# A mixture-of-experts router: two experts found by two masked searches, or by the instructions for a row's eight largest values and their places

## Chip, cores and metric

One core of a Trainium2 chip, the others idle. The metric is the time of one execution on the device in microseconds (us), lower is better. All data are float32.

## The reference

Two layers of a decoder trunk on 256 tokens of width 1024. A layer has three token mixers in parallel (forgetting attention, dilated attention, a Mamba-2 scan), cross-attention into 256 memory tokens, and a mixture of 32 SwiGLU experts of width 512, of which each token takes two. The part that matters here is the router:

```python
g_logits = (xt @ wg) + bg                       # 4 groups
g_sel = argmax(g_logits)                        # one group per token
e_logits = ((xt @ we) + be).reshape(T, 4, 8)
e_in = take_along_axis(e_logits, g_sel)         # its 8 experts
top_v, top_i = lax.top_k(e_in, 2)               # the two experts of the token
gates = softmax(top_v) * softmax(g_logits)[g_sel]
eid = g_sel * 8 + top_i
# then y[token] += gate * (silu(x @ w1[e]) * (x @ w3[e])) @ w2[e]
```

## The kernel before, in words

The kernel is written by hand for each engine, with semaphores between the engines. Tokens lie in two tiles (t = 0, 1) of 128. A layer first does its dense part (projections, mixers, cross-attention), then the router, then the experts in eight quads of four (`quad`, q = 0 to 7).

**Weights.** The experts' weights, 201 MB a layer, are read by SyncE's queue (SP) in units of 2 MB, twelve a quad, into a ring of six places (`ring`); a place is loaded again when PE has used it. Of the first quad's units some lie in buffers that the dense part has left (`ahead`, `conv_mem`, `fox_ssd`, `keys_values`, `proj_ht`, half a unit in `dqt_sco`), so the whole first quad but half a unit is asked for ahead of the router's end. That last half unit and everything behind it wait for a ring place that PE must free by the first quad's products.

**The router** runs once per layer. PE makes the logits of a tile, 36 columns (`logits`). DVE takes them, scaled and with the bias (`take_logits`, L1424), chooses the group (`choose_group`: maximum L1415, ties L1416, lowest place L1417, mask L1430, masked expert logits `em` L1431) and then the experts. A choice of one expert, `choose_expert`, is again maximum, ties times falling numbers, maximum of these, and a comparison that gives a one-hot of 32 (L1415, L1416, L1417, L1437). Between the two choices `without_first` takes the first expert out of the row (L1440). `known` adds the two one-hots (L1443). PE then makes each token's rank in its expert's list by products with a triangle of ones, and the number of tokens of each expert (`rank`, `total`); DVE multiplies (`rank_of`, L1449) and compares with place numbers, which gives the selection matrix of the first quad (`select_tile`, L1051). PE gathers the tokens with it (`gather` in its `quad`), DVE scales what was gathered (L1078), and the first unit's products start.

The order on each engine is the order in the code. `link` makes DVE wait on its own semaphore until the instruction ahead is done, so that nearly every router instruction starts when the last has finished. `dve.sem_inc` is a step of its own on DVE's sequencer. The semaphore `chosen_ready` tells PE of choices: in a layer it goes up behind tile 0's sum, behind each one-hot of tile 1, and behind tile 1's sum. While PE waits for these it runs idle products of 256 columns (`idle_products`), whose results nobody reads; `N_IDLE` says how many at the three places. Each float32 product appears in the trace as two records, so four idle products are x8.

The tiles of these steps are views: the logits `lg` and the selection lie in `proj_ht`; `ties`, `em`, `oh` (one-hots), `gates`, `chosen` and `rank` in `Y`, maxima and gates in `rt`. PE's products are all on L1528, its transposes on L1535, and `bank` is a PSUM bank. `ring_load` (L599), `head_loads` (L627, L635) and `dense_load` issue the loads. Behind the router, `shifts`, two exponentials on ScalarE (ACT) and `gates_and_passes` make the gates while PE already multiplies.

Of the kernel before, what the change touches and what calls it, by code (L numbers as in the profile page):

```python
# [8 lines left out]
F32 = mybir.dt.float32  # L9
I32 = mybir.dt.int32  # L10
ALU = mybir.AluOpType
ACT = mybir.ActivationFunctionType
AX = mybir.AxisListType

P = 128
# [29 lines left out]
for _n, _w in (("ident", P), ("tri", 3 * P), ("causal", 2 * P), ("dilated", 3 * P), ("cos", NT * 8),  # L45
               ("sin", NT * 8), ("pair", 2), ("slots", CAP), ("caps", 8), ("down", NE)):
    CONST[_n] = (_o, _w)
    _o += _w
# [162 lines left out]
V_MOE = 1  # L211
N_IDLE = (4, 4, 2)
G_X, G_MEM, G_2 = 0, 1, 2
# [25 lines left out]
def trunk(nc, a, out):  # L239
    with ExitStack() as ctx:  # L240
        def sb(name, shape, dt=F32):
            return ctx.enter_context(nc.sbuf_tensor(name, shape, dt))
# [42 lines left out]
        negA = sb("negA", [P, SH])  # L285
        rt = sb("rt", [P, NT, 8])
        passes = sb("passes", [P, 2])
        passes_i = sb("passes_i", [P, DEPTH + 1], I32)
# [70 lines left out]
        gates, chosen, rank = view(Yf, 768, NT, NE), view(Yf, 832, NT, NE), view(Yf, 896, NT, NE)  # L359
        chosen_flat = view(Yf, 832, NT * NE)  # L360
        PT = view(Yf, 0, 2, 2 * S)

# [96 lines left out]
        e_shift, e_exp = sem("e_shift", 1), sem("e_exp", 1)  # L459
        chosen_ready, sel_begun = sem("chosen_ready", 2 + NT), sem("sel_begun", 1)  # L460
        places_set = [sem(f"places_set{l}") for l in range(DEPTH)]
# [19 lines left out]
        def bk(l, job):  # L481
            return bank[PLACE[l, job][0]]
# [514 lines left out]
        def _(dve):  # L997
# [107 lines left out]
            for l in range(DEPTH):  # L1105
# [303 lines left out]
                g_gate, e21, p1, p2 = rt[:, :, 3:4], rt[:, :, 4:5], rt[:, :, 5:6], rt[:, :, 6:7]  # L1409
                top = rt[:, :, 7:8]  # L1410

                def first_of(t, src, n, most):

                    tmp = ties[:, t, 0:n]
                    link(v.tensor_reduce(most, src, AX.X, ALU.max))  # L1415
                    link(v.scalar_tensor_tensor(tmp, src, most, c_("down")[:, 0:n], ALU.is_equal, ALU.mult))  # L1416
                    link(v.tensor_reduce(top[:, t], tmp, AX.X, ALU.max))  # L1417
                    return tmp

# [8 lines left out]
                def choose_group(t):  # L1428
                    tmp = first_of(t, lg[:, t, 0:NG], NG, rt[:, t, 0:1])
                    link(v.tensor_tensor(rg[:, t, 2, :], top[:, t].to_broadcast([P, NG]), tmp, ALU.is_gt))  # L1430
                    link(v.scalar_tensor_tensor(em[:, t, :].rearrange("p (g e) -> p g e", g=NG),  # L1431
                                                rg[:, t, 2, :].unsqueeze(2).to_broadcast([P, NG, EPG]), -BIG,
                                                lg[:, t, NG:].rearrange("p (g e) -> p g e", g=NG), ALU.mult, ALU.add))

                def choose_expert(t, k):
                    tmp = first_of(t, em[:, t, :], NE, rt[:, t, 1 + k:2 + k])
                    return v.tensor_tensor(oh[:, k, t], tmp, top[:, t].to_broadcast([P, NE]), ALU.is_equal)  # L1437

                def without_first(t):
                    link(v.scalar_tensor_tensor(em[:, t, :], oh[:, 0, t], -BIG, em[:, t, :], ALU.mult, ALU.add))  # L1440

# [12 lines left out]
                choose_group(0)  # L1454
                link(choose_expert(0, 0))
                without_first(0)
                link(choose_expert(0, 1))
                known(0)
                take_logits(1)
                choose_group(1)  # L1460
                link(choose_expert(1, 0))
                dve.sem_inc(chosen_ready, 1)
                without_first(1)
                link(choose_expert(1, 1))
                dve.sem_inc(chosen_ready, 1)
# [5 lines left out]
                def shifts():  # L1471
                    v.tensor_tensor(rg[:, :, 1, :], lg[:, :, 0:NG], rt[:, :, 0:1].to_broadcast([P, NT, NG]), ALU.subtract
                                    ).then_inc(g_shift, 1)
                    v.tensor_tensor(e21, rt[:, :, 2:3], rt[:, :, 1:2], ALU.subtract).then_inc(e_shift, 1)

# [50 lines left out]
        def _(pe):  # L1526
# [172 lines left out]
            for l in range(DEPTH):  # L1699
# [321 lines left out]
                idle_products(("rank", 1), N_IDLE[1])  # L2021
                mm(bk(l, ("rank", 1))[:, 0:NE], ones, chosen[:, 0, :], stop=False)
                for k in range(2):
                    if k == 1:
                        idle_products(("total",), N_IDLE[2])
                    pe.wait_ge(chosen_ready, at(chosen_ready, l, 2 + k))
                    last = mm(bk(l, ("rank", 1))[:, 0:NE], tri[:, 0:P], oh[:, k, 1], start=False, stop=k == 1)
                last.then_inc(filled(l, ("rank", 1)), 1)
                job = ("total",)
                pe.wait_ge(chosen_ready, at(chosen_ready, l, 2 + NT))  # L2030
                for t in range(NT):
# [15 lines left out]
def constants():  # L2047
# [26 lines left out]
    put("caps", (np.arange(8) * CAP)[None, :])  # L2074
    put("down", (NE - np.arange(NE))[None, :])
    return con
# [59 lines left out]
```

## Time and profile before

| | us |
|---|---|
| median of three runs | 1405.57 |
| lowest, highest | 1405.39, 1405.90 |
| the profiled execution | 1405.9 |
| its span, first to last instruction | 1404.1 |
| PE busy, of the span | 1146.6 (82%) |
| DVE busy | 330.8 (24%) |
| ACT busy | 199.0 (14%) |
| POOL busy | 45.9 (3%) |
| mean granted TensorE clock | 0.922 of full speed |
| read from HBM | 475.92 MB, 340 GB/s over the span |

Each line but the first two is of one profiled execution. Busy time of PE counts matmuls that overlap, so it doesn't say how near PE is to its peak. The layers follow one another: dense part to about 283 us, router, experts to about 737; then the dense part of layer 1 to about 965, its router, and experts to the end. The line numbers in the profile are those of the kernel before.

### The profile page before, as it was taken

What the parts mean: (1) busy time and instruction counts of PE and PEld (TensorE: products, weight loads), DVE (VectorE), ACT (ScalarE), POOL (GpSimd) and SP (SyncE); (2) the same over time, 40 slices, a digit from 0 to 9 for tenths busy, and PEclk for the clock granted to TensorE, in tenths of its full rate; (3) what the DMA queues carried; (4) which work ended last, traced back from release to release, by engine and by line L of the source; (5) the groups of instructions that cost most, each with busy time, mean ns of one, the idle gap of its engine ahead of it and who ended that gap; (6) DMA issues with size and microseconds to landing.
All of it is one profiled execution on the core that took longest, in us unless ns stands there. A gap on an engine that the chain in (4) does not pass through costs nothing.

```text
span 1404.1 us, 14437 instructions
## 1 busy us (share of the span) xinstructions
PE 1146.6 (82%) x5946; PEld 540.5 (38%) x5946; DVE 330.8 (24%) x867; ACT 199.0 (14%) x460; POOL 45.9 (3%) x87
## 2 busy tenths in 40 slices
PE   8999999997869687587859999999967756666565
PEld 5775455552323232222315786466312212122121
DVE  2216544142121110110102286233211101101011
ACT  3024413210101000000002252231000000000000
POOL 1111001000000000000000200100000000000000
PEclk9999999999989798888979999999997988888888
DMA  9563274389999999999998344545999999999997
GB/s 388 218 240 120 100 284 156 150 318 427 432 430 431 430 429 431 429 430 432 429 430 337 128 180 163 224 183 207 424 431 429 431 431 428 431 430 432 429 431 332
DMA packets 36021, 477.99 MB, mean 340 GB/s; under 512 B 4374, under 2 KB 4846, under 8 KB 6254
## 3 DMA queue, kind: packets, MB, share of 16 engines
q1 hardware_dynamic: 35031, 475.25, 81.5%
q10 hardware_dynamic: 919, 1.74, 0.3%
q8 instruction: 51, 0.84, 0.2%
q14 instruction: 20, 0.16, 0.0%
HBM read 475.92 MB, written 1.05 MB: 340 GB/s over the span
## 4 chain that ended last, share of the span: by engine, by line
PE 50%; DMA 43%; DVE 4%; issue 1%; ACT 1%; POOL 0%; DVEq 0%; SPq 0%; ACTq 0%; POOLq 0%
PE bank L1528 48%; DMA ring<-experts 43%; PE bank L1535 2%; DVE fox_ssd L1262 0%; DVE proj_ht L1090 0%; DVE X L1100 0%; DMA con<-const 0%; DVE proj_ht L1014 0%; DVE Y L1416 0%; DVE Y L1353 0%; DVE Y L1348 0%; ACT proj_ht L794 0%; DVE keys_values L1019 0%; DVE dqt_sco L1352 0%; DVE rt L1417 0%
## 5 line engine op out<-in xcount | busy, mean ns | idle before, releaser
L1528 PE MATMUL bank<-ring,proj_ht 128*32 128x512 f32 (+3 forms) x3376 | 575.2, 668 | 202.3 <-DMA ring<-experts 190.1
L1528 PEld LDWEIGHTS bank<-ring,proj_ht 128*32 128x32 f32 (+1 forms) x3376 | 182.3, 130 | 529.7 <-DMA ring<-experts 264.5
L1100 DVE TENSOR_TENSOR X<-X,bank 128x512 f32<-128x512 f32 x64 | 44.0, 687 | 305.1 <-PE bank L1528 305.1
L1528 PE MATMUL bank<-ring,H 128*128 128x512 f32 x256 | 112.5, 593 | 0.0
L1528 PE MATMUL bank<-proj_ht,H 128*128 128x128 f32 x512 | 73.2, 295 | 22.9 <-DVE proj_ht L1045 16.7
L1528 PEld LDWEIGHTS bank<-proj_ht,H 128*128 128x128 f32 x512 | 64.2, 201 | 59.9 <-issue 32.8
L1090 DVE SCALAR_TENSOR_TENSOR proj_ht<-Y,bank 128x512 f32<-128x512 f32 x16 | 17.1, 1066 | 260.6 <-PE bank L1528 260.6
L1528 PE MATMUL bank<-fox_ssd,proj_ht 128*128 128x512 f32 (+1 forms) x160 | 68.1, 635 | 3.5 <-ACT fox_ssd L798 2.2
L1528 PEld LDWEIGHTS bank<-ring,H 128*128 128x128 f32 x256 | 48.0, 190 | 55.8 <-issue 55.0
L1528 PE MATMUL bank<-ahead,conv_mem 128*128 128x512 f32 x128 | 59.9, 624 | 1.8 <-DVE keys_values L1019 1.8
L1528 PE MATMUL bank<-ring,conv_mem 128*128 128x512 f32 x128 | 56.5, 594 | 0.0
L1528 PE MATMUL bank<-proj_ht,ring 128*128 128x256 f32 x256 | 56.1, 380 | 0.0
L1078 DVE TENSOR_TENSOR proj_ht<-bank,g 128x256 f32<-128x256 f32 x64 | 27.1, 425 | 114.3 <-PE bank L1528 114.3
L1528 PEld LDWEIGHTS bank<-proj_ht,ring 128*128 128x128 f32 x256 | 48.5, 190 | 6.5
L787 ACT ACTIVATE Y<-bank 128x512 f32<-128x512 f32 x16 | 9.6, 597 | 275.7 <-PE bank L1528 263.7
L798 ACT COPY fox_ssd<-bank 128x512 f32<-128x512 f32 x32 | 18.7, 585 | 194.1 <-PE bank L1528 194.1
L789 ACT COPY proj_ht<-bank 128x256 f32<-128x256 f32 x16 | 6.0, 372 | 277.6 <-PE bank L1646 277.6
L1528 PEld LDWEIGHTS bank<-fox_ssd,proj_ht 128*128 128x128 f32 (+1 forms) x160 | 25.8, 188 | 48.5 <-issue 40.3
L1528 PEld LDWEIGHTS bank<-ahead,conv_mem 128*128 128x128 f32 x128 | 24.9, 200 | 32.7 <-issue 32.7
L1528 PEld LDWEIGHTS bank<-ring,conv_mem 128*128 128x128 f32 x128 | 23.8, 190 | 27.4 <-issue 27.3
L761 ACT ACTIVATE proj_ht<-bank,ss 128x512 f32<-128x512 f32 (+2 forms) x32 | 18.5, 581 | 109.5 <-PE bank L1528 109.5
L1367 DVE TENSOR_TENSOR X<-X,bank 128x512 f32<-128x512 f32 x16 | 11.0, 688 | 84.1 <-PE bank L1528 84.1
(214 smaller groups left out, 769.2 us busy)
## 6 DMA issues: line engine op xcount, KB each, us to landing
ring<-experts SPq DMA_DIRECT2D x178, 2048.0 KB, 25.5
ring<-dense SPq DMA_DIRECT2D x24, 2048.0 KB, 8.1
ahead<-dense SPq DMA_DIRECT2D x4, 2048.0 KB, 23.9
ring<-dense SPq DMA_DIRECT2D x6, 1024.0 KB, 17.6
ahead<-experts SPq DMA_DIRECT2D x3, 2048.0 KB, 13.1
conv_mem<-experts SPq DMA_DIRECT2D x3, 2048.0 KB, 17.4
fox_ssd<-experts SPq DMA_DIRECT2D x2, 2048.0 KB, 10.6
keys_values<-experts SPq DMA_DIRECT2D x2, 2048.0 KB, 8.1
```

The costliest lines, as they stand in the source:

```text
L761: nc.scalar.activation(dst, src, ACT.Copy, scale=scale).then_inc(read(l, job), 1)
L787: nc.scalar.activation(SIGM, bank[B_UP[0]][:, :], ACT.Tanh, scale=0.5).then_inc(s.up_tanh, 1)
L789: nc.scalar.copy(SELT, bank[B_SELT][:, 0:S]).then_inc(s.SELT_ready, 1)
L798: nc.scalar.copy(YS[:, c * 512:(c + 1) * 512], bank[B_DOWN[c]][:, :]).then_inc(s.YS_ready, 1)
L1078: v.tensor_tensor(XG[:, 2 * i:2 * i + 2, :], view(bank[B_GATH[i % 2]], i // 2 * 2 * P, 2, P), bc(my_gain[:, 2 * i:2 * i + 2], 2, P), ALU.m ...
L1090: v.scalar_tensor_tensor(HID, SIGM.rearrange("p (q c) -> p c q", c=4), 0.5, bank[B_UP[1]][:, :].rearrange("p (q c) -> p c q", c=4), ALU.mu ...
L1100: v.tensor_tensor(x, x, bank[scatter_bank(s, q, i)][:, :], ALU.add).then_inc(s.x_added, 1)
L1367: v.tensor_tensor(x, x, bk(l, job)[:, :], ALU.add).then_inc(read(l, job), 1)
L1528: return nc.tensor.matmul(dst, lhsT, rhs, start=start, stop=stop)
L1535: last = nc.tensor.transpose(bk(l, job)[0:src.shape[1], i * P:i * P + src.shape[0]], src, ident[0:src.shape[0], 0:src.shape[0]])
```

## The change

The two searches for an expert are replaced, per tile, by three instructions (`choose_experts`): `max`, which gives the eight largest values of a row of 32 in order; `max_index`, which gives the places of eight values in the row, as unsigned integers; and one comparison of the first two places, each repeated 32 times, with the numbers 0 to 31, which gives both one-hots (2x32 elements). `choose_group` keeps its own search over four, with a shorter row of falling numbers. The two semaphore steps for tile 1's one-hots become one behind both. PE runs its two rank products with them one right behind the other, and the idle products go from 4, 4, 2 to 2, 3. The difference of the two largest values is read from the new tile `best` (in `Y`), and `best_at` is a new buffer of integers. The constants have four columns more.

```diff
--- before.py
+++ after.py
@@ -8,6 +8,7 @@
 
 F32 = mybir.dt.float32
 I32 = mybir.dt.int32
+U32 = mybir.dt.uint32
 ALU = mybir.AluOpType
 ACT = mybir.ActivationFunctionType
 AX = mybir.AxisListType
@@ -43,7 +44,7 @@
 CONST = {}
 _o = 0
 for _n, _w in (("ident", P), ("tri", 3 * P), ("causal", 2 * P), ("dilated", 3 * P), ("cos", NT * 8),
-               ("sin", NT * 8), ("pair", 2), ("slots", CAP), ("caps", 8), ("down", NE)):
+               ("sin", NT * 8), ("pair", 2), ("slots", CAP), ("caps", 8), ("down", NG), ("expert", NE)):
     CONST[_n] = (_o, _w)
     _o += _w
 CONST_W = _o
@@ -209,7 +210,8 @@
 N_PARAMS = 3
 
 V_MOE = 1
-N_IDLE = (4, 4, 2)
+N_IDLE = (2, 3)
+TOP = 8
 G_X, G_MEM, G_2 = 0, 1, 2
 
 
@@ -284,6 +286,7 @@
         CUM = sb("CUM", [P, NT, 12])
         negA = sb("negA", [P, SH])
         rt = sb("rt", [P, NT, 8])
+        best_at = sb("best_at", [P, NT, TOP], U32)
         passes = sb("passes", [P, 2])
         passes_i = sb("passes_i", [P, DEPTH + 1], I32)
         over = sb("over", [P, 8])
@@ -358,6 +361,7 @@
         oh = view(Yf, 640, 2, NT, NE)
         gates, chosen, rank = view(Yf, 768, NT, NE), view(Yf, 832, NT, NE), view(Yf, 896, NT, NE)
         chosen_flat = view(Yf, 832, NT * NE)
+        best = view(Yf, 960, NT, TOP)
         PT = view(Yf, 0, 2, 2 * S)
 
         XP = [view((sq, dqt_flat)[n // 4], n % 4 * S, S) for n in range(2 * XH)]
@@ -457,7 +461,7 @@
         xprobs = sem("xprobs", 2 * XH)
         g_shift, g_exp = sem("g_shift", 1), sem("g_exp", 1)
         e_shift, e_exp = sem("e_shift", 1), sem("e_exp", 1)
-        chosen_ready, sel_begun = sem("chosen_ready", 2 + NT), sem("sel_begun", 1)
+        chosen_ready, sel_begun = sem("chosen_ready", 1 + NT), sem("sel_begun", 1)
         places_set = [sem(f"places_set{l}") for l in range(DEPTH)]
         x_out = sem("x_out")
         half_set = sem("half_set")
@@ -1407,15 +1411,6 @@
 
                 bias, w = view(row, ROWS["router_bg"][0], NG + NE), NG + NE
                 g_gate, e21, p1, p2 = rt[:, :, 3:4], rt[:, :, 4:5], rt[:, :, 5:6], rt[:, :, 6:7]
-                top = rt[:, :, 7:8]
-
-                def first_of(t, src, n, most):
-
-                    tmp = ties[:, t, 0:n]
-                    link(v.tensor_reduce(most, src, AX.X, ALU.max))
-                    link(v.scalar_tensor_tensor(tmp, src, most, c_("down")[:, 0:n], ALU.is_equal, ALU.mult))
-                    link(v.tensor_reduce(top[:, t], tmp, AX.X, ALU.max))
-                    return tmp
 
                 def take_logits(t):
                     job = ("router", t)
@@ -1426,18 +1421,22 @@
                     dve.sem_inc(read(l, job), 1)
 
                 def choose_group(t):
-                    tmp = first_of(t, lg[:, t, 0:NG], NG, rt[:, t, 0:1])
-                    link(v.tensor_tensor(rg[:, t, 2, :], top[:, t].to_broadcast([P, NG]), tmp, ALU.is_gt))
+
+                    logits, tmp, most, top = lg[:, t, 0:NG], ties[:, t, 0:NG], rt[:, t, 0:1], rt[:, t, 7:8]
+                    link(v.tensor_reduce(most, logits, AX.X, ALU.max))
+                    link(v.scalar_tensor_tensor(tmp, logits, most, c_("down"), ALU.is_equal, ALU.mult))
+                    link(v.tensor_reduce(top, tmp, AX.X, ALU.max))
+                    link(v.tensor_tensor(rg[:, t, 2, :], top.to_broadcast([P, NG]), tmp, ALU.is_gt))
                     link(v.scalar_tensor_tensor(em[:, t, :].rearrange("p (g e) -> p g e", g=NG),
                                                 rg[:, t, 2, :].unsqueeze(2).to_broadcast([P, NG, EPG]), -BIG,
                                                 lg[:, t, NG:].rearrange("p (g e) -> p g e", g=NG), ALU.mult, ALU.add))
 
-                def choose_expert(t, k):
-                    tmp = first_of(t, em[:, t, :], NE, rt[:, t, 1 + k:2 + k])
-                    return v.tensor_tensor(oh[:, k, t], tmp, top[:, t].to_broadcast([P, NE]), ALU.is_equal)
-
-                def without_first(t):
-                    link(v.scalar_tensor_tensor(em[:, t, :], oh[:, 0, t], -BIG, em[:, t, :], ALU.mult, ALU.add))
+                def choose_experts(t):
+
+                    link(v.max(best[:, t, :], em[:, t, :]))
+                    link(v.max_index(best_at[:, t, :], best[:, t, :], em[:, t, :]))
+                    link(v.tensor_tensor(oh[:, :, t, :], c_("expert").unsqueeze(1).to_broadcast([P, 2, NE]),
+                                         best_at[:, t, 0:2].unsqueeze(2).to_broadcast([P, 2, NE]), ALU.is_equal))
 
                 def known(t):
                     link(v.tensor_tensor(chosen[:, t, :], oh[:, 0, t], oh[:, 1, t], ALU.add))
@@ -1452,16 +1451,11 @@
                 take_logits(0)
                 transposed_x("xT", g3[:, l, :], 1)
                 choose_group(0)
-                link(choose_expert(0, 0))
-                without_first(0)
-                link(choose_expert(0, 1))
+                choose_experts(0)
                 known(0)
                 take_logits(1)
                 choose_group(1)
-                link(choose_expert(1, 0))
-                dve.sem_inc(chosen_ready, 1)
-                without_first(1)
-                link(choose_expert(1, 1))
+                choose_experts(1)
                 dve.sem_inc(chosen_ready, 1)
                 known(1)
                 rank_of(0)
@@ -1471,7 +1465,7 @@
                 def shifts():
                     v.tensor_tensor(rg[:, :, 1, :], lg[:, :, 0:NG], rt[:, :, 0:1].to_broadcast([P, NT, NG]), ALU.subtract
                                     ).then_inc(g_shift, 1)
-                    v.tensor_tensor(e21, rt[:, :, 2:3], rt[:, :, 1:2], ALU.subtract).then_inc(e_shift, 1)
+                    v.tensor_tensor(e21, best[:, :, 1:2], best[:, :, 0:1], ALU.subtract).then_inc(e_shift, 1)
 
                 def next_memory():
 
@@ -2020,14 +2014,12 @@
                 mm(bk(l, ("rank", 0))[:, 0:NE], tri[:, 0:P], chosen[:, 0, :]).then_inc(filled(l, ("rank", 0)), 1)
                 idle_products(("rank", 1), N_IDLE[1])
                 mm(bk(l, ("rank", 1))[:, 0:NE], ones, chosen[:, 0, :], stop=False)
+                pe.wait_ge(chosen_ready, at(chosen_ready, l, 2))
                 for k in range(2):
-                    if k == 1:
-                        idle_products(("total",), N_IDLE[2])
-                    pe.wait_ge(chosen_ready, at(chosen_ready, l, 2 + k))
                     last = mm(bk(l, ("rank", 1))[:, 0:NE], tri[:, 0:P], oh[:, k, 1], start=False, stop=k == 1)
                 last.then_inc(filled(l, ("rank", 1)), 1)
                 job = ("total",)
-                pe.wait_ge(chosen_ready, at(chosen_ready, l, 2 + NT))
+                pe.wait_ge(chosen_ready, at(chosen_ready, l, 1 + NT))
                 for t in range(NT):
                     last = mm(bk(l, job)[:, 0:NE], ones, chosen[:, t, :], start=t == 0, stop=t == NT - 1)
                 last.then_inc(filled(l, job), 1)
@@ -2072,7 +2064,8 @@
     put("pair", p % 32 == np.arange(2)[None, :])
     put("slots", np.arange(CAP)[None, :] + 1)
     put("caps", (np.arange(8) * CAP)[None, :])
-    put("down", (NE - np.arange(NE))[None, :])
+    put("down", (NG - np.arange(NG))[None, :])
+    put("expert", np.arange(NE)[None, :])
     return con
```

On DVE, in the router of a layer, behind the group's choice of tile 0 and up to the logits of tile 1 (`Y` holds `em`, `ties`, `oh`, `best` and `chosen`; `rt` the maxima). Before:

```order
L1431 SCALAR_TENSOR_TENSOR Y<-rg,proj_ht 128x32
L1415 TENSOR_REDUCE rt<-Y 128x1
L1416 SCALAR_TENSOR_TENSOR Y<-Y,rt,con 128x32
L1417 TENSOR_REDUCE rt<-Y 128x1
L1437 TENSOR_TENSOR Y<-Y,rt 128x32
L1440 SCALAR_TENSOR_TENSOR Y<-Y 128x32
L1415 TENSOR_REDUCE rt<-Y 128x1
L1416 SCALAR_TENSOR_TENSOR Y<-Y,rt,con 128x32
L1417 TENSOR_REDUCE rt<-Y 128x1
L1437 TENSOR_TENSOR Y<-Y,rt 128x32
L1443 TENSOR_TENSOR Y<-Y 128x32
L1424 SCALAR_TENSOR_TENSOR proj_ht<-bank,ss,row 128x36
```

and in the change:

```order
L1430 SCALAR_TENSOR_TENSOR Y<-rg,proj_ht 128x32
L1436 MAX Y<-Y 128x8
L1437 MAX_INDEX best_at<-Y 128x8
L1438 TENSOR_TENSOR Y<-con,best_at 128x2x32
L1442 TENSOR_TENSOR Y<-Y 128x32
L1419 SCALAR_TENSOR_TENSOR proj_ht<-bank,ss,row 128x36
```

Nine instructions between the masked logits and the sum of the one-hots have become three. Tile 1 has the same two pieces.

On PE, from the logits of tile 1 to the gather of the first quad (`con` 128x256 are idle products, `Y,con` the rank and total products, `proj_ht,H` the gather). Before:

```order
L1528 MATMUL bank<-wr,proj_ht 128x36 x8
L1528 MATMUL bank<-con 128x256 x4
L1528 MATMUL bank<-Y,con 128x32
L1528 MATMUL bank<-con 128x256 x4
L1528 MATMUL bank<-Y,con 128x32 x2
L1528 MATMUL bank<-con 128x256 x2
L1528 MATMUL bank<-Y,con 128x32 x3
L1528 MATMUL bank<-proj_ht,H 128x128 x8
```

and in the change:

```order
L1522 MATMUL bank<-wr,proj_ht 128x36 x8
L1522 MATMUL bank<-con 128x256 x2
L1522 MATMUL bank<-Y,con 128x32
L1522 MATMUL bank<-con 128x256 x3
L1522 MATMUL bank<-Y,con 128x32 x5
L1522 MATMUL bank<-proj_ht,H 128x128 x8
```

The idle products fall from ten to five, and of the last five rank and total products four stand behind the wait for tile 1's choice, where there were three.

## Rows read from the trace of the kernel before

**Rows 1.** The page: its first line, and the chain that ended last by engine.

```profile
span 1404.1 us, 14437 instructions
...
PE 50%; DMA 43%; DVE 4%; issue 1%; ACT 1%; POOL 0%; DVEq 0%; SPq 0%; ACTq 0%; POOLq 0%
```

**Rows 2.** Windows: stretch, PE, PEld, DVE, ACT, POOL busy (records), clock, DMA share, GB/s.

```profile
292.00:295.00 3.00, 2.92 (x23) 2.66 (x22) 1.34 (x8) 0.30 (x2) 0.00 (x0) 1.00 0.41 169
295.00:298.00 3.00, 2.85 (x30) 0.87 (x33) 0.67 (x2) 0.00 (x0) 0.00 (x0) 1.00 0.00 0
340.00:700.00 360.00, 267.79 (x1536) 98.80 (x1524) 46.88 (x83) 24.20 (x53) 3.56 (x8) 0.88 1.01 430
```

**Rows 3.** The chain in order of time, router of layer 0: start, duration, what.

```profile
285.75 0.20 DVE rt L1415
...
285.97 0.26 DVE Y L1416
...
287.89 0.20 DVE Y L1443
...
288.30 0.27 DVE proj_ht L1424
...
289.77 0.20 DVE rt L1415
...
291.80 0.20 DVE Y L1437
...
292.13 0.20 DVE Y L1443
...
293.16 1.62 PE bank L1528 x12
```

**Rows 4.** The chain at the turn of the layers, in layer 1's router, at the end.

```profile
734.13 2.73 PE bank L1528 x16
...
967.28 0.20 DVE rt L1415
...
974.69 1.62 PE bank L1528 x12
...
1370.57 25.63 DMA ring<-experts
...
1396.25 1.97 PE bank L1528 x16
...
1398.97 1.97 PE bank L1528 x4
```

**Rows 5.** Tile rt, all of its instructions: count, duration in ns min/median/max, starts, forms.

```profile
L1415 DVE TENSOR_REDUCE rt<-Y x8: 186/186/187, 285.8 to 972.6; 128x1 f32<-128x32 f32 x8
...
L1415 DVE TENSOR_REDUCE rt<-proj_ht x4: 147/152/157, 284.7 to 970.2; 128x1 f32<-128x4 f32 x4
...
L1492 DVE TENSOR_TENSOR Y<-Y,rt x2: 227/227/227, 302.3 to 983.9; 128x64 f32<-128x64 f32 x2
```

**Rows 6.** Timeline of PE, its weight loads and SyncE's queue around the router, layer 0.

```profile
284.33 1.95 PE L1528 MATMUL bank<-wr,proj_ht 128*128 128x36 f32 x16 [0.43 <-DVE proj_ht L1014]
...
286.11 1.97 PE L1528 MATMUL bank<-con 128*128 128x256 f32 x8
...
292.10 0.97 PE L1528 MATMUL bank<-Y,con 128*128 128x32 f32 x6
...
293.15 1.86 PEld L1528 LDWEIGHTS bank<-proj_ht,H 128*128 128x128 f32 x16 [0.20 <-DVE proj_ht L1051]
...
297.40 0.33 SPq L627 DMA_DIRECT2D ring<-experts  x1
...
299.12 5.88 SPq L599 DMA_DIRECT2D ring<-experts  x3
```

**Rows 7.** Timeline of PE in the second quad, and a window of the first.

```profile
347.67 3.64 PE L1528 MATMUL bank<-ring,proj_ht 128*32 128x512 f32 x16 [6.78 <-DMA ring<-experts]
...
311.00:314.00 3.00, 1.44 (x10) 0.62 (x6) 1.06 (x1) 0.96 (x2) 0.00 (x0) 1.00 1.03 433
```

## Prediction, written before the changed kernel had run

> **What bounds the kernel now.** I read the page first, for the chain of work that ended last. It has PE and the loads of expert weights in nearly equal parts and VectorE (DVE) at 4% [rows 1]: DVE matters only where it stands between the other two. Then the windows, for the DMA: through the expert stage the queue runs without a pause at 430 GB/s, so that stage's length is its bytes over that rate, and its end follows from when the loads start again. They do not run all the time before it. In the three microseconds from 292 the DMA's busy share is 0.41, in the three from 295 nothing [rows 2]: the twelve units of the first quad are on the chip or landed, every place for the next is taken, and the queue waits until PE frees one. So what delays PE ahead of that moment delays the whole stage by as much.
>
> What holds PE there is told by the chain in order of time [rows 3]. It is DVE alone, one small linked instruction after another, from 285.75 to 293.16, when the gather products start; the first load is issued at 297.40 [rows 6]. In layer 1 the same instruction starts at 967.28 and the gather at 974.69 [rows 4]: 7.41 us in both layers. Behind that the chain runs through DMA to the end, 25.63 us of it in the last piece, then 16 products, ScalarE's copy and four products. So a microsecond taken from this DVE stretch ought to come off the time once in each layer, with nothing between to swallow it. The dense stage of layer 1 starts behind the end of the first expert stage and moves with it.
>
> **The edits, part by part.** *Removed:* per tile of 128 tokens nine instructions, two searches of four (maximum, ties, lowest place, one-hot) and the masking between. For tile 0 they take 287.89 - 285.75 = 2.14 us. For tile 1, 292.13 - 289.77 = 2.36; the extra 0.22 is two semaphore steps that DVE does between instructions. The last of the nine shows one: it starts at 291.80 and the next at 292.13, 0.33 where a plain instruction of this size takes 0.22 from start to start (285.75 to 285.97) [rows 3]. One such step goes, one of 0.10 stays.
>
> *Added:* per tile a MAX, a MAX_INDEX and one comparison of 2x32 elements. Neither of the first two occurs in the trace. A reduction of 32 elements lasts 186 ns and one of 4 lasts 152, so 1.2 ns an element, and the step to the next start adds 0.034 to the duration [rows 5]. **MAX**: from 0.22, if it is a reduction and no more, to 0.49, if the row goes by once for each of the eight places (152 ns + 252 x 1.2 + 34). I take 0.23, a reduction with eight results to put out in place of one: each input element is still read once. **MAX_INDEX**: two inputs, eight values to be taken in and a row to be compared with them. From 0.22, as one reduction, to 0.68, eight values taken in (157 + 34 ns = 0.19) and eight passes (0.49). I take the taking-in and one pass, 0.19 + 0.22 = 0.41, nearer to the lower end because the row's reductions are the nearest rows. **The comparison**: 64 elements last 227 ns, so 0.26 with the step [rows 5]. Together 0.90, between 0.70 and 1.43.
>
> The choice for MAX_INDEX rests on its operands. The Trainium skill (VectorE: DVE Perf Modes, section "Two Vector instructions with no wait between them") lists MATCH_VALUE_LOAD and FIND_INDEX_8 as two instructions; if MAX_INDEX is that pair, 0.41 stands, and if it were one instruction of 0.22, the time would be 4 x 0.19 = 0.8 us lower still. No run of before shows which.
>
> *Sum on DVE:* tile 0 saves 2.14 - 0.90 = 1.24, tile 1 saves 2.36 - 0.90 - 0.10 = 1.36, together 2.60 us a layer. Nothing new is reached by coming early: the logits of tile 1 are taken at 288.30, now 1.24 earlier at 287.06, and PE has made them by 284.33 + 1.95 = 286.28 [rows 3, 6].
>
> *PE's part:* the idle products fall from ten to five. They cover a wait and none is on the path: eight records, four idle products, take 1.97 us [rows 6]; two end near 287.1, against 286.8 for the first tile's choice plus its sum, and three more end near 288.9, while the second tile's choice is there at about 289.4. The rank of tile 0, made behind the first two at about 287.3, is read by DVE only after the second choice. But the two rank products that ran one by one now both start behind the last choice. Six records take 0.97 there, so two more take 0.32, and PE was idle 0.20 before the gather [rows 6]: 0.12 late. Bounds: nothing, to 0.32. A layer gains 2.60 - 0.12 = 2.48.
>
> *The rest:* the constants grow by four columns and e21 reads another tile, the same number of elements: nothing. The exponentials wait for nothing new. The comparison reads integers and writes one-hots with a stride; I price it as any 64 elements.
>
> *Whether the load queue can follow:* it is idle from about 292 + 0.41 x 3 = 293.2 to 297.4 and is asked 2.48 earlier, at 294.9, behind its last load. Late next is what was late before: PE's gather and the first unit.
>
> **Sum.** 2 x 2.48 = 5.0 us. The profiled execution took 1405.9 (span 1404.1) and would take 1400.9; it is 0.3 above the median of the three runs shown. From the median: 1405.57 - 5.0 = **1400.6**. With the bounds of the added instructions, a layer gains 2.48 + 0.40 = 2.88 or 2.48 - 1.06 = 1.42: 1399.8 to 1402.7.
>
> **Rivals.**
> *A. The load queue hides it.* If the loads were limited by the DMA alone, an earlier PE would only wait longer: 1405.6. For it: 430 GB/s without a pause from there to the end. Against it: the three empty microseconds ahead [rows 2].
>
> *B. The end of a stage falls to the lower clock.* TensorE's granted clock goes up and down in the expert stage. Sixteen products take 3.64 us after 6.78 of waiting, and the same sixteen take 1.97 in the tail [rows 4, 7]. A shift of 5 us can deal this anew: last unit +1.67 and the four products behind it, 1.97, up to +1.9. Time 1400.6 + 3.6 = 1404.2, no change by measure. For: it is a matter of what PE did just before. Against: before, the tail is at the full clock after waits like the others. It may also go the other way: at the turn to layer 1 the last sixteen take 2.73 [rows 4], and 1.97 would give 0.8 back.
>
> *C. Slower: the clock drops in the router stage.* Five idle products are gone and PE now waits about 0.5 us before the second choice. If the clock fell to half there, the gather (1.62) and the first unit would take 3.64/1.97 = 1.85 times as long, +1.4 and +1.67, and the 1.72 us from the first load to the second [rows 6] +1.46: 4.5 late against 2.48 early, in both layers 1405.6 + 4.0 = 1409.6. It decides as soon as the gather starts at the lower clock. For: the sixteen products at 3.64 are just such products at half speed, after a wait [rows 7]. Against: with only 1.44 of 3 us busy, in the stretch from 311, it stayed at 1.00 [rows 7], and the stretch here stays busier than that. The Trainium skill (TensorE: Matmul & The Clock Gate, section "What's actually happening") has the clock go to 1.2 GHz when the engine idles; by that rule this case would give the same 1409.6, and the row from 311 speaks against its being reached here.
>
> *D. Slower: eight searches inside one instruction.* If MAX and MAX_INDEX each do eight full reductions of 0.22, they cost 1.76 and 1.95, the three 3.97 per tile: 1.83 more than the nine, less one step of 0.10 in tile 1. In four tiles +7.1, with PE's 0.12 twice: 1412.9. It decides once the pair costs over 1.88. Against it: nothing on DVE in this trace repeats its fixed part within an instruction.
>
> **Chances.** The forecast 0.80, A 0.04, B 0.07, C 0.05, D 0.04. A measurement of this kernel tells a change from none at about 0.2%, 2.8 us. The forecast's whole band is faster, down to its upper bound of 1402.7 (2.9 below); A and B are no change; C and D are slower. The range holds the forecast's band, with 0.8 below for the clock: 1399.0 to 1402.8. Faster 0.80, within 0.2% 0.11, slower 0.09.
>
> **What would show it.** Right: from the first MAX to the sum of one-hots some 0.90 us for tile 0; MAX near 0.2 and MAX_INDEX, one record or two, near 0.4; from the first MAX to the gather 4.9 us where 7.41 stood; the first load issued 2.5 earlier behind the router, by the same distance in both layers; the empty time of the DMA down from some 4 us to some 1.7; granted clock 1.00 until then. Wrong: MAX or MAX_INDEX over 0.7; PE starting the gather well behind DVE's selection; a granted clock under 1.00 between router and first load; or both starts early by 2.5 and the end not early by 5, and then the tail or the turn between the layers has a longer product group than before.

## The result, and the profile after

The changed kernel takes 1398.95 us, median of six runs, beside 1404.75 for the kernel before (six runs). The ratio is 0.9953, with a 95% interval of 0.9938 to 0.9968: faster by 0.5%. One of the six runs of the changed kernel, 1688.52 us, fell in a slower state at a mean granted clock of 0.641; it isn't in the ratio, and the median without it is 1398.72. The predicted 1400.6 had the right sign and the right cause, but the measured time lies 0.05 us below the range of 1399.0 to 1402.8 (0.3 below it at 1398.72). In each router more was won than was forecast. And the kernel before stood lower: the first three of its six runs are those that the prediction started from, median 1405.57, and the other three took 1404.03 to 1404.11.

The page of the changed kernel, first line and chain by engine, to be held against [rows 1]. The execution that was profiled took 1401.94, 3.0 above the median; why is told below.

```profile
span 1400.1 us, 14375 instructions
...
PE 48%; DMA 46%; DVE 4%; issue 1%; ACT 1%; POOL 0%; SPq 0%; DVEq 0%; ACTq 0%; POOLq 0%
```

The chain in order of time through the router of layer 0 (start, duration, what), beside [rows 3]:

```profile
286.35 0.20 DVE Y L1430
...
286.58 0.20 DVE Y L1436
...
286.81 0.28 DVE best_at L1437 x2
...
287.10 0.24 DVE Y L1438
...
287.36 0.20 DVE Y L1442
...
287.77 0.27 DVE proj_ht L1419
...
289.24 0.20 DVE Y L1436
...
289.47 0.27 DVE best_at L1437 x2
...
289.77 0.24 DVE Y L1438
...
290.11 2.67 PE bank L1522 x20
```

From the first MAX (L1436) to the sum of the one-hots (L1442) it is 0.78 us, where nine instructions took 2.14. In tile 1 it is 289.24 to 290.14, 0.90 us where 2.36 stood. MAX_INDEX, L1437, is two records. The tile `best_at` shows them, with the number of them, duration in ns min/median/max, and first and last start; the last line is that of MAX, from the view of its line:

```profile
L1437 DVE MATCH_VALUE_LOAD best_at<-Y x4: 92/92/92, 286.8 to 965.8; 128x8 f32 x4
L1437 DVE FIND_INDEX8 best_at<-Y x4: 184/186/186, 286.9 to 965.9; 128x8 uint32<-128x32 f32 x4
L1438 DVE TENSOR_TENSOR Y<-con,best_at x4: 225/225/227, 287.1 to 966.1; 128x64 f32<-128x64 f32 x4
```

```profile
L1436 DVE MAX8 Y<-Y x4: 195/195/195, 286.6 to 965.6; 128x8 f32<-128x32 f32 x4
```

The timeline of PE, its weight loads, DVE and SyncE's queue there (start, duration, engine, line, what, idle time before), beside [rows 6]:

```profile
286.81 0.09 DVE L1437 MATCH_VALUE_LOAD best_at<-Y 128x8 f32 x1
286.88 0.19 DVE L1437 FIND_INDEX8 best_at<-Y 128x8 uint32<-128x32 f32 x1
...
290.11 1.08 PE L1522 MATMUL bank<-Y,con 128*128 128x32 f32 x8 [0.40 <-DVEq L1459]
290.14 0.19 DVE L1442 TENSOR_TENSOR Y<-Y 128x32 f32<-128x32 f32 x1
...
291.16 1.86 PEld L1522 LDWEIGHTS bank<-proj_ht,H 128*128 128x128 f32 x16
...
295.41 0.33 SPq L631 DMA_DIRECT2D ring<-experts  x1
```

FIND_INDEX8 starts 0.07 us behind MATCH_VALUE_LOAD, about when that one ends, without the step of 0.03 that a link adds elsewhere. PE's eight rank and total records take 1.08, where six took 0.97, and the gather follows without a pause. From the first MAX to the gather it is 291.16 - 286.58 = 4.58 us, where 7.41 stood: **2.83 us a layer**. From gather to first load it is 4.25, as before (293.15 to 297.40). In the windows the DMA's empty time is shorter, and the expert stage runs at the same 430 GB/s [rows 2]:

```profile
290.00:293.00 3.00, 2.89 (x24) 2.81 (x24) 1.33 (x8) 0.30 (x2) 0.00 (x0) 1.00 1.00 426
293.00:296.00 3.00, 2.85 (x30) 0.87 (x33) 0.68 (x2) 0.00 (x0) 0.00 (x0) 1.00 0.30 126
...
340.00:700.00 360.00, 270.60 (x1540) 100.30 (x1540) 46.95 (x83) 24.23 (x53) 3.57 (x8) 0.87 1.01 430
```

Two times 2.83 is 5.66 us, and 1404.75 - 5.66 = 1399.09, 0.1 above the measured median. (The ratio by itself would make it 6.6 us, 4.5 to 8.7 by its interval.)

The first trace of either kernel differs from the other in three more places, and these differences partly cancel. Layer 0's router starts 0.83 us later in the changed kernel (286.35 against 285.52). The chain at the turn to layer 1 is shorter than before's, and in the tail it is longer [rows 4]:

```profile
737.21 1.92 PE bank L1522 x16
739.13 1.02 PE bank L1529 x8
...
1384.82 2.99 PE bank L1522 x16
...
1387.83 0.59 ACT fox_ssd L802
...
1388.47 5.77 PE bank L1522 x20
```

Before, the sixteen products at the turn took 2.73 and 5.97 us more of products stood behind them; here the transposes (L1529) follow sixteen products of 1.92. In the tail the sixteen took 1.97 before and 2.99 here. So I took two theories to the chip. **Theory 1:** the change saves 2.83 us in each router and nothing else, and what is left is TensorE's clock, dealt anew in each execution. **Theory 2:** the shift itself makes the turn faster, and part of the gain is there.

### The profile page after: what moved, and what is told of

Same layout as the page of the kernel before. It is cut to its first block, busy times and chain, and to the rows that moved or that the text cites. A ratio compares the mean times of both kernels' runs of the same rounds, so it can differ in the third digit from the quotient of the medians.

```text
span 1400.1 us, 14375 instructions
## 1 busy us (share of the span) xinstructions
PE 1147.2 (82%) x5926; PEld 540.4 (39%) x5926; DVE 326.1 (23%) x847; ACT 199.1 (14%) x460; POOL 46.1 (3%) x87
## 3 DMA queue, kind: packets, MB, share of 16 engines
q10 hardware_dynamic: 919, 1.74, 0.3%
## 4 chain that ended last, share of the span: by engine, by line
PE 48%; DMA 46%; DVE 4%; issue 1%; ACT 1%; POOL 0%; SPq 0%; DVEq 0%; ACTq 0%; POOLq 0%
PE bank L1522 46%; DMA ring<-experts 45%; PE bank L1529 2%; DMA ring<-dense 1%; DVE fox_ssd L1266 0%; DVE proj_ht L1094 0%; DVE X L1104 0%; DVE Y L1357 0%; DVE Y L1352 0%; DVE keys_values L1023 0%; DVE proj_ht L1018 0%; DVE dqt_sco L1356 0%; ACT proj_ht L798 0%; DVE dqt_sco L1259 0%; ACT H L950 0%
## 5 line engine op out<-in xcount | busy, mean ns | idle before, releaser
L1522 PE MATMUL bank<-fox_ssd,proj_ht 128*128 128x512 f32 (+1 forms) x160 | 65.2, 616 | 3.5 <-ACT fox_ssd L802 2.2
```

Source lines behind the costliest of these rows:

```text
L1522: return nc.tensor.matmul(dst, lhsT, rhs, start=start, stop=stop)
```

## The experiments

Two lengths are read from every trace: from the start of the masked-logits instruction of tile 0 (L1430 here, L1431 before) to the gather's first weight load ("router"), and from there to the first ring load that SyncE issues ("to the load"). Two more hold the rest behind layer 0's router: from that load to the masked logits of layer 1 (the turn lies in it), and from layer 1's first load to the end of the span (the tail lies in it).

| run | router, layers 0 and 1 | to the load | load to layer 1's logits | load to end | ratio to before, interval |
|---|---|---|---|---|---|
| before, first trace | 7.63, 7.63 | 4.25, 4.24 | 669.7 | 425.2 | |
| before again | 7.62, 7.62 | 4.25, 4.25 | 667.2 | 425.6 | 0.9994 (0.9986 to 1.0003) |
| changed, first trace | 4.81, 4.80 | 4.25, 4.25 | 667.3 | 428.4 | 0.9953 (0.9938 to 0.9968) |
| changed, again | 4.81, 4.81 | 4.25, 4.25 | 667.3 | 424.9 | 0.9954 (0.9942 to 0.9966) |
| changed, third time | 4.81, 4.81 | 4.24, 4.25 | 667.1 | 425.7 | 0.9950 (0.9931 to 0.9968) |
| no MAX_INDEX | 4.22, 4.22 | 4.24, 4.25 | 667.6 | 425.7 | 0.9952 (0.9939 to 0.9966) |
| idle products 4, 4 | 5.35, 5.34 | 4.26, 4.26 | 669.7 | 428.2 | 0.9974 (0.9963 to 0.9985) |
| idle products 0, 0 | 5.41, 5.03 | 6.77, 5.50 | 667.2 | 424.9 | 0.9991 (0.9980 to 1.0002) |
| before, idle products 2, 2, 1 | 7.81, 7.63 | 6.47, 5.57 | 667.1 | 424.9 | 1.0021 (1.0006 to 1.0035) |
| five pairs | 9.03, 9.64 | 5.64, 6.16 | 667.3 | 425.4 | 1.0057 (1.0039 to 1.0075) |
| five pairs, idle products 6, 7 | 9.03, 9.02 | 4.24, 4.25 | 666.9 | 427.6 | 1.0024 (1.0015 to 1.0033) |
| busy last quad | 4.81, 4.81 | 4.25, 4.25 | 669.5 | 426.9 | 0.9980 (0.9971 to 0.9989) |
| busy last quad but one unit | 4.81, 4.81 | 4.24, 4.24 | 667.6 | 425.8 | 0.9959 (0.9943 to 0.9976) |
| the same, no MAX_INDEX | 4.21, 4.21 | 4.25, 4.25 | 667.8 | 425.6 | 0.9941 (0.9924 to 0.9958) |

Not in the table is the stretch ahead of layer 0's masked logits. It is 285.5, 286.0 and 285.7 us in the three traces of the kernel before (the last with fewer idle products), 286.4, 286.5 and 286.8 in those of the changed kernel, and 285.6 to 286.9 in its variants. The edit doesn't touch this stretch but for four more columns of constants; whether it costs some tenths there isn't shown.

**Both kernels again,** without an edit.

> The kernel before, once more, as the level to compare with. Theory 1 (the change saves 2.83 us in each router and nothing else; what the traces of before and after differ by beside that is TensorE's clock at the turn of the layers and in the tail, which falls as it will in each execution): ratio 1.000 within 0.001, and the turn from the last landing to the first transposes of layer 1, 9.4 us in the first trace of before, may come out shorter. Theory 2 (the shift itself makes the turn faster): the turn is 9.4 us here again.

> The changed kernel, once more. Theory 1: 5.7 us under before, ratio 0.9960, and a turn and a tail whose lengths may differ from those of its first trace (which had the turn at the full and the tail partly at the lower clock). Theory 2: the turn gives 2 to 3 us more each time, ratio near 0.994.

> The changed kernel a third time, beside these. Theory 1: 4.81 and 4.25 us again in both layers, ratio 0.995 to 0.996, single executions above that by 2.4 (turn at the lower clock), 3.2 (tail) or both.

The turn of the kernel before was the short one this time. Its chain there:

```profile
739.50 1.92 PE bank L1528 x16
741.42 1.02 PE bank L1535 x8
```

So Theory 2 falls as it was stated: the kernel before has the short turn too, here and with fewer idle products (667.2 and 667.1). Three traces of the changed kernel have the same two router lengths and tails of 424.9, 425.7 and 428.4. The stretches outside the routers (start, turn and tail, without the 4.25 us to the load) add up to 1378.8 to 1382.0 us in them and to 1377.7 to 1380.4 in the three of the kernel before, so no trace shows a gain there. The ratio stays at 0.9950 to 0.9954. Theory 1 asked for 0.9960, which lies inside every interval but above all three ratios, by 0.8 to 1.4 us; that the shift makes the long turn rarer would fit this as well, and it isn't ruled out. The clock goes with the lengths. Windows of the turn in the first trace of before (over its long turn) and in its second (the clock is the third number from the right):

```profile
734.00:739.00 5.00, 4.18 (x18) 1.25 (x19) 0.00 (x0) 0.59 (x1) 0.00 (x0) 0.61 0.99 417
739.00:744.00 5.00, 5.00 (x24) 1.36 (x23) 1.38 (x2) 0.43 (x1) 0.00 (x0) 0.70 1.04 444
```

```profile
735.50:739.50 4.00, 3.06 (x17) 0.81 (x9) 0.89 (x2) 0.59 (x1) 0.00 (x0) 1.00 1.02 427
739.50:744.50 5.00, 5.00 (x31) 2.53 (x32) 2.70 (x5) 1.01 (x2) 0.00 (x0) 1.00 1.02 436
```

The tail of the changed kernel, in its first trace (long), in two windows, and in its second (short):

```profile
1384.80:1388.50 3.70, 3.00 (x17) 0.54 (x17) 0.00 (x0) 0.59 (x1) 0.00 (x0) 0.60 0.45 190
1388.50:1394.20 5.70, 5.68 (x20) 1.58 (x20) 1.38 (x2) 0.00 (x0) 0.00 (x0) 0.66 0.18 68
```

```profile
1384.00:1389.00 5.00, 3.91 (x20) 1.09 (x20) 0.81 (x2) 0.59 (x1) 0.00 (x0) 1.00 0.51 216
```

**MAX_INDEX left out.** This kernel leaves out the handling of two experts with exactly equal logits.

```diff
-link(v.max_index(best_at[:, t, :], best[:, t, :], em[:, t, :]))
-link(v.tensor_tensor(oh[:, :, t, :], c_("expert")..., best_at[:, t, 0:2]..., ALU.is_equal))
+link(v.tensor_tensor(oh[:, :, t, :], em[:, t, :].unsqueeze(1).to_broadcast([P, 2, NE]),
+                     best[:, t, 0:2].unsqueeze(2).to_broadcast([P, 2, NE]), ALU.is_equal))
```

> MAX_INDEX left out: the one-hots come from comparing the row itself with its two largest values (it leaves out the handling of two experts with exactly equal logits). Theory 1: each tile loses the 0.29 us of MATCH_VALUE_LOAD and FIND_INDEX8, so 4.00 us from the first MAX to the gather in place of 4.58, 1.2 us under the changed kernel, ratio to before 0.9951. If the pair were hidden behind PE's idle products, nothing.

The trace shows what was expected: 4.22 in place of 4.81, 0.59 less in each layer, twice the 0.29 of the pair. The times don't: 0.9952 beside 0.9954, and the interval of either is wider than the 1.2 us in question. That 0.9952 is close to the expected 0.9951 is luck, as the changed kernel beside it stood at 0.9954 and not at 0.9960.

**Idle products at 4 and 4.** The edit is `N_IDLE = (2, 3)` to `(4, 4)`.

> The changed kernel with its idle products at 4 and 4 in place of 2 and 3. Theory 1: the idle products of before would now end late. Eight of them take 3.9 us and two products 0.3 between; from 286.9 on they end near 291.1, while tile 1's choice is there at 290.1: the gather comes 1.0 us later in each layer, 2 us in all, ratio 0.9974. A rival, that idle products keep the clock up and earn something: ratio under 0.996.

PE is late by 0.54 us in each layer, not 1.0: the eight records of four idle products start 1.81 us before the next product (286.59 to 288.40), where I had counted 1.97. The ratio came out at the expected 0.9974 by luck: the median is 4.0 us above the changed kernel's, of which the routers explain 1.1. Its runs go from 1399.28 to 1405.43, and its trace has both the long turn and the long tail, so its time doesn't measure the 0.54. That the cut in idle products belongs to the change is shown by the trace: with 4 and 4, 0.54 of the 2.83 us that DVE wins in a layer are lost in PE's queue.

**No idle products,** `N_IDLE = (0, 0)`.

> The changed kernel without any idle products in the router stage. Theory 1 (PE waits for DVE there, and the stretch is too short for the clock): masked logits to gather stays 4.81 us, gather to first load 4.25, granted clock 1.00, ratio to before 0.996. Rival C of the prediction (the clock drops in the router stage): PE has nothing for some 1.5 us before the second choice; gather and first unit come at the lower clock, 4.25 becomes up to 7.3, and the ratio is near 1.000.

What happens is the fall of the clock that rival C of the prediction described. In the timeline of layer 0 PE waits 0.65 and 1.32 us, its products get longer from the first wait on, and the gather takes 3.76 where 2.05 is usual:

```profile
285.67 1.95 PE L1522 MATMUL bank<-wr,proj_ht 128*128 128x36 f32 x16 [0.43 <-DVE proj_ht L1018]
288.27 1.03 PE L1522 MATMUL bank<-Y,con 128*128 128x32 f32 x4 [0.65 <-DVEq L1443]
290.62 1.92 PE L1522 MATMUL bank<-Y,con 128*128 128x32 f32 x8 [1.32 <-DVEq L1459]
292.35 3.76 PE L1522 MATMUL bank<-proj_ht,H 128*128 128x128 f32 x16
```

In the windows the granted clock, which stands at one of two levels, 1.00 or 0.50, is 0.50 from 288 on. The 0.94 of the first window puts the fall at its very end, inside the wait of 0.65 and ahead of the one of 1.32:

```profile
286.00:288.00 2.00, 1.62 (x15) 1.50 (x14) 1.72 (x11) 1.74 (x1) 0.00 (x0) 0.94 0.99 426
288.00:290.00 2.00, 1.03 (x4) 0.93 (x4) 1.43 (x9) 0.00 (x0) 0.00 (x0) 0.50 0.94 369
290.00:292.00 2.00, 1.38 (x7) 1.38 (x7) 1.34 (x7) 0.00 (x0) 0.00 (x0) 0.50 1.06 426
```

It costs 0.60 + 0.22 us before the gathers and 2.52 + 1.25 behind them, 4.6 in all. The median is 1403.85, against 1399.01 for the changed kernel when it ran again, and the ratio 0.9991: nearly the whole gain is gone.

**The kernel before with 2, 2 and 1 idle products.**

> The kernel before with five idle products (2, 2, 1) in place of ten: the cut in idle products without the new instructions. Theory 1 has PE idle 1.0 to 1.3 us in each wait now. The run without idle products fell to half the clock after waits of 0.65 and 1.32 us, so either this one does too, then gather to first load is over 4.25 and the ratio up to 1.004; or the waits are short enough, then 7.63 and 4.25 stay and the ratio is 1.000.

The clock falls here also, in both layers: gather to load is 6.47 and 5.57. So the smaller number of idle products is good only with the shorter DVE chain. Alone it makes the kernel slower: the trace has 0.18 more in the router and 2.22 and 1.32 more behind the gathers, 3.7 us, and the ratio is 1.0021, 3.0 us.

**Five pairs of MAX and MAX_INDEX per tile,** once with 2 and 3 idle products and once with 6 and 7.

```diff
 link(v.max_index(best_at[:, t, :], best[:, t, :], em[:, t, :]))
+for _ in range(4):
+    link(v.max(best[:, t, :], em[:, t, :]))
+    link(v.max_index(best_at[:, t, :], best[:, t, :], em[:, t, :]))
```

> The changed kernel with MAX and MAX_INDEX done five times per tile in place of once, idle products unchanged at 2 and 3. A pair takes 0.23 + 0.29 us, so a tile takes 2.08 longer. Theory 1: the DVE stretch lies on the path in full: 4.81 + 4.16 = 8.97 us from masked logits to gather in both layers, in all 8.3 us over the changed kernel, ratio near 1.002. If PE, which now waits over 2 us twice, falls to the lower clock, the 4.25 us from gather to first load become up to 7.3 and the ratio up to 1.006.

> As with five pairs per tile, but with 6 and 7 idle products, four more in each wait, so that PE has work through it. Theory 1: 8.97 us and 4.25 us again, the same time as the kernel with five pairs and few idle products if that one keeps its clock, and less if it doesn't. A single product costs 0.225 to 0.25 us a record, so six end 2.9 us behind the logits, before the choice.

With PE kept busy the router takes 9.03 and 9.02 where 8.97 was expected, and the load follows 4.24 and 4.25 behind: four more pairs in two tiles cost 4.22 us of path, 0.53 each. DVE time lies on the path in full in both layers. With few idle products PE waited 1.74 and 1.06 us in layer 0, not over 2, and the same instructions cost more: 1.39 and 1.91 us from gather to load and 0.6 before the second gather, 3.9 us, and the medians, 1412.04 and 1408.50, differ by 3.5. Against the changed kernel the routers of the busy one account for 8.4 us, while its ratio puts it 9.8 us higher; its turn is short and its tail 427.6, with the clock at 0.50 in it. The windows of the two around the gather show the reason, first with few, then with many:

```profile
294.00:296.00 2.00, 2.00 (x16) 1.91 (x16) 0.95 (x6) 0.30 (x2) 0.00 (x0) 0.91 0.06 25
296.00:298.00 2.00, 2.00 (x12) 1.41 (x14) 0.85 (x2) 0.00 (x0) 0.00 (x0) 0.50 0.00 0
```

```profile
296.00:298.00 2.00, 1.95 (x16) 1.76 (x16) 0.82 (x5) 0.30 (x2) 0.00 (x0) 1.00 0.00 0
298.00:300.00 2.00, 1.90 (x20) 0.68 (x24) 0.41 (x2) 0.00 (x0) 0.00 (x0) 1.00 0.00 0
```

**A busy last quad.** This tests what makes turn and tail long in some executions. Four idle products ahead of each unit of the last quad of a layer, into the bank of the hidden layer's transposes.

```diff
+def spin():
+    if s is first and q == NQ - 1:
+        for _ in range(4):
+            mm(bank[B_HIDT][:, 0:S], ident, tri[:, 0:S])
...
+spin()
 u = landed_unit(i)...
...
+spin()
 rows = last_rows(c)
```

> The changed kernel with four idle products ahead of each of the twelve units of the last quad of a layer, where PE otherwise waits for the unit to land (they write to a bank that nobody reads then). Theory: the two lengths of the turn (9.4 or 7.0 us from the last landing but one to the transposes) and of the tail (first load of layer 1 to the end, 425 or 428 us) are TensorE's clock in the waits for the last units. With the engine busy there the turn is always the short one and the tail 425 us, the executions lie within 1 us of each other, and the median is 0.5 to 1 us under the changed kernel, about 1398.3. Rival: the lengths come from the DMA, and nothing changes, or the idle products get in the way of the units and the end comes up to 1.8 us later.

The last sixteen products took 1.97 us at turn and tail, with the clock at 1.00 all through. But the last unit had landed when PE came to its idle products, and they stood on the path: a piece of the chain that has 20 records elsewhere has 28 here, 5.57 and 5.61 us. The kernel is slower than the changed one (0.9980). In the next two, the idle products ahead of the very last unit are left out (`if c == 0: spin()`), and the second of them leaves MAX_INDEX out too.

> As the kernel with idle products in the last quad, but with none ahead of the very last unit, which there had landed already (28 records in one piece of the chain, eight of them idle). Theory: without them the 1.8 to 2.1 us that they cost at the turn and in the tail are gone and the clock is still up: from first load of layer 0 to the masked logits of layer 1 667.3, from first load of layer 1 to the end 425, in every execution; median about 1398.5 and all executions within 1 us. Rival: the long lengths (669.7, 428.3) come back in some executions, then what makes them isn't the waits of the last quad.

> The same with the one-hots from comparing the row with its two largest values (MAX_INDEX left out; it leaves out the handling of two experts with equal logits). Theory: 4.22 us from masked logits to gather in place of 4.81, as in the first trace of that kernel, and 1.2 us under the kernel with idle products in the last quad, about 1397.3; this time to be seen in the times also, as the clock's scatter is gone.

In the windows of turn and tail, in the first of these two, the clock is 1.00, and the lengths are 667.6 and 425.8:

```profile
700.00:740.00 40.00, 37.33 (x238) 17.58 (x231) 3.25 (x5) 2.73 (x5) 0.00 (x0) 1.00 1.01 432
1360.00:1396.00 36.00, 31.13 (x190) 13.76 (x182) 3.81 (x5) 2.13 (x4) 0.00 (x0) 1.00 0.81 341
```

But the other half of the expectation failed: seven runs lie between 1399.16 and 1402.42 with a median of 1400.86, hardly narrower and no better than the changed kernel beside them (1398.47 to 1402.35, median 1399.36). So the clock in the last quad is one cause of the scatter at most; what else moves single executions by some 3 us stays open. With MAX_INDEX left out as well the median is 1398.16 and the ratio 0.9941, the lowest of all. That is 2.7 us under the kernel with MAX_INDEX, where 1.2 was expected and the routers show 1.2, and its interval overlaps those of that kernel and of the changed one: the times don't tell the 1.2 us here either.

## Why the prediction was right and wrong

The path and the cause were right; two terms of the sum were mis-sized, and the level from which the sum was taken didn't hold. MAX_INDEX was put at 0.41 us and takes 0.29, PE's two extra records were put at 0.12 us late and cost nothing, and the starting level of 1405.57 was 1404.75 by six runs. The gain of a router, 2.83 us, lies inside the 1.42 to 2.88 that the prediction gave. With the two terms right, or with the level right, the range would have held the time; by how little it fell outside is chance.

**What bounds.** Right. DVE's chain in the router holds PE, PE holds the first load, and the expert stage follows at 430 GB/s. The 4.25 us from gather to load came back to 0.01 in every run that kept its clock, and layer 0's first load came 1.99 us earlier, the router's gain less the 0.83 by which the router began later.

**The added instructions.** MAX was put at 0.23 and takes 0.23 from start to start; the comparison was put at 0.26 and takes 0.26. MAX_INDEX was put at 0.41 and takes 0.29: I counted the taking-in of eight values as a full linked instruction of 0.19, but it lasts 0.09, and the search starts 0.07 behind its start. Four times 0.12 is 0.5 us. The Trainium skill (VectorE: DVE Perf Modes, section "Two Vector instructions with no wait between them") has MAX_INDEX's pair as two instructions, and the trace agrees: 92 and 186 ns.

**PE's two extra records.** Put at 0.12 late, measured nothing: from the sum of tile 1's one-hots to the gather it is 1.02 us in both kernels (292.13 to 293.15, 290.14 to 291.16). Two records added 0.11 to PE, less than the 0.20 of slack, where I had taken 0.32 from the mean of six records. That mean held a wait: ten such records without one take 1.20 in the run with 4 and 4 idle products, 0.12 each and not 0.16. Twice 0.12 is 0.2 us.

**The level.** The sum was made from 1405.57. The kernel before had a median of 1404.75 over six runs, and its single runs went from 1403.15 to 1410.41 on the chips used later. Of the 1.65 us between 1400.6 and 1398.95, 0.8 is this level, 0.7 the two terms, and 0.1 is left. With the median of 1398.72 it is 0.4 that is left, well within the up to 3.9 us over which the other five runs of the changed kernel spread. The range left out the scatter of the level on the low side; it had 0.8 there, for the clock at the turn, and needed that and more. What it should have held is the spread of the kernel before itself, of which three runs within 0.5 us had shown too little.

**Rival A** (the queue hides it) is refuted: the loads started earlier and the end came earlier. **Rival D** (eight searches in one instruction) is refuted by 195 and 186 ns. **Rival B** is seen in single executions, the profiled one among them: its tail is at the lower clock and 3.5 us longer than in the same kernel's next trace. With it came the sign that the prediction gave for this rival: against the first trace of before the end came only 4.0 us early. The place was another: the sixteen products of the unit ahead took 2.99 and twenty behind them 5.77, while the last four took 1.97 as ever. The kernel before had the long turn in one of three traces, and the changed kernel the long tail in one of three, so the lower clock comes in either kernel. That the shift leaves its frequency as it was is not shown.

**Rival C** did not come true for the change, whose granted clock stayed at 1.00, but my reason for a low chance was wrong. I read one stretch, from 311, in which PE idled for more than half of the time at full clock, and took it as a floor. Without idle products PE was busy for 1.62 of the 2 us from 286, and the clock fell at their end. The five idle products that were left are what kept it up; I had given them no part in this, only that they cover a wait and none is on the path. The fall was priced too high as well, at 4.5 us late in each layer. Without idle products it cost 3.1 in layer 0 and 1.5 in layer 1, 4.6 together, as the clock was back while the first unit's products ran: nearly the change's gain, and not twice it. The Trainium skill (TensorE: Matmul & The Clock Gate, section "What's actually happening") has the clock fall when the engine idles. The runs agree in direction, and short waits between small products were enough: 1.00 to 0.50 in a wait of 0.65 us.

## What to carry to other kernels

In this kernel the DMA-bound stage hides nothing that delays the moment at which its queue can start: look in the windows for empty DMA time, and at the chain just before it. There a handful of 0.2 us instructions was worth its full length in every layer. Where products that compute nothing fill a wait, resize them with the wait: too many stand in the queue when the data is ready (0.54 us a layer here), too few lose the clock, which cost 1.2 to 2.5 us behind the gather. And before a range is given for half a per cent, ask how far the old kernel's own runs spread.

## What the runs showed of the hardware

DVE's MAX8 over 32 elements takes 195 ns, 9 more than a reduction of the same row, and FIND_INDEX8 186, as long as that reduction; MATCH_VALUE_LOAD takes 92, and FIND_INDEX8 starts 0.07 us behind its start, so the eight largest values and their places come in 0.52 us from start to start. A comparison whose second input is unsigned integers, repeated by a stride of zero, takes 225 ns, as 64 float elements do.

TensorE's clock fell in the router without idle products from 1.00 to 0.50 in a wait of 0.65 us, and in the kernel before with half of its idle products it was at 0.50 behind one wait of 0.98 us. With waits of 0.40 and 0.43 us and idle products between, in the changed kernel, it stayed at 1.00. It stayed at 0.50 through the gather in layer 0, whose sixteen records took 3.76 in place of 2.05, and in the run without idle products it was at 1.00 again from 298 on, in the middle of the first unit's products.
